# Two-layer diffusion backbone on eight cores: adaLN vectors on VectorE, feed-forward seams reordered, and other edges of the passes

## The chip, the cores and the metric

The kernel runs on all 8 cores of one Trainium2 chip. The time is device microseconds (us) of the slowest core; the three executions before the change gave 3063.31, 3065.48 and 3479.92, median 3065.48. The cores share no data while they run: each holds 2560 columns of the problem, 256 context tokens and 2304 latent tokens (half of one batch element and a halo), and computes both layers for them. Matmuls run on TensorE (PE), elementwise work on VectorE (DVE), ScalarE (ACT) and GpSimd (POOL); POOL's queue also issues all weight transfers, and SyncE's queue (SP) those of the activations, the tables and the output.

## The reference

Each of two layers is a half-step SwiGLU feed-forward (FFN1), a token mixing (pooling beside windowed attention), and a second feed-forward (FFN2). Ahead of each stands an RMSNorm, scaled and shifted by vectors that one linear map, adaLN, makes from the conditioning vectors `c` (latent columns) and `c_ctx` (context columns); a third vector gates what is added back.

```python
def norm_modulate(x, g, shift, scale):
    return rmsnorm(x, g) * (1 + scale) + shift
def swiglu(n, w_in, w_out):
    a, b = jnp.split(n @ w_in, 2, axis=-1)
    return (jax.nn.silu(a) * b) @ w_out
...
for l in range(DEPTH):                        # DEPTH 2, D_MODEL 1024, D_FF 2816, N_MOD 9
    mx = (jax.nn.silu(c) @ w_mod[l] + b_mod[l]).reshape(B, N_MOD, 1, D_MODEL)
    mc = (jax.nn.silu(c_ctx) @ w_mod[l] + b_mod[l]).reshape(N_MOD, D_MODEL)
    h = h + 0.5 * mx[:, 2] * swiglu(norm_modulate(h, norm_ffn1[l], mx[:, 0], mx[:, 1]), ...)
    ...                                       # the same for the context stream with mc
    h = h + mx[:, 5] * mix_latent(norm_modulate(h, norm_mix[l], mx[:, 3], mx[:, 4]), ...)
    h = h + 0.5 * mx[:, 8] * swiglu(norm_modulate(h, norm_ffn2[l], mx[:, 6], mx[:, 7]), ...)
return rmsnorm(h, norm_final)
```

## The kernel before

**Data.** The residual stream stays in on-chip memory for the whole run as `hT`, f32, 128 partitions x 8 channel blocks x 2560 columns. Everything else shares an arena (`arena` in the profile) that the feed-forward and the mixing lay out anew, so a transfer for the one can have to wait for the last reader of the other. `ps` is PSUM, eight banks of 128x512 f32.

**Order.** No scheduler decides the order. `S.op`, `S.mm` and `S.dma` append instructions to an engine's queue in the order in which the Python code calls them, and each queue runs in that order; `S` adds the semaphore waits from the keys in `reads` and `writes`. An instruction that waits holds up all that is behind it on its engine. Every matmul stands on line 125 (all of a group but the last) or 123 (the last of a group), every transfer on line 143.

**A feed-forward** (`ffn`) runs over two column segments of 1280 columns or fewer, each in subtiles of 512, 512 and 256 (or what is left). The *in-pass* has 22 slots `j`: `in_load(j)` brings 512 KB of weights (`wab`, three buffers), then for each subtile 16 matmuls, a Silu on ACT (L525) and a product on DVE (L527) that writes block `j` of `g`. The *out-pass* has 8 steps `d`: `wo_load(d)` brings 704 KB (`wo`, two buffers), then for each subtile 22 matmuls and a residual update on DVE (L486). What lies where one pass ends and the next begins is called a seam here.

**Side work.** `interleave(main, side)` hangs the norm of the next segment (`seg_norm`) or of the mixing's first tile (`mix_tail`) between the steps of the out-pass, a fixed number (rounded up) after each until none is left. A norm of one tile is eight squares (ACT L407, or POOL L410), each followed at once by a matmul with ones that sums it, then two activations for the reciprocal root (L421, L423), then eight products (DVE L449) and eight modulations (ACT L451). `mix_tail` puts the mixing's weight loads (`mix_loads`: `win` in two parts, `cmask`, `bandT`) behind the first step.

**adaLN.** A layer has 72 chunks of `wmod`, 256 KB each (9 vectors of 8 chunks). `mod_chunk` loads one into one of three buffers and multiplies it with the two conditioning vectors in 8 matmuls of 128x2; after 8 chunks `mod_finish` adds the bias (DVE L362). The first two vectors of layer 0 are needed at once and are loaded at the start (`wx`, sixteen buffers); the other 56 chunks of layer 0 hang as `extra` on the slots of its FFN1, two to a slot, and all 72 of layer 1 on the slots of layer 0's FFN2.

**The start** (`l0_first`) loads columns 0 to 511, whose norm holds both context and latent columns and so makes two modulations for each block (16 in all), then the sixteen chunks, then the other columns; the first three slots run over tile 0, then tile 1, then tile 2, each normed just ahead.

**The end** (`last_out`) runs the last out-pass tile by tile, so every `wo` is loaded once for each tile; the final norm of a tile (L860, three `ofin` buffers, output transfers `outT`) hangs on the steps of the next, and that of the last 512 columns comes behind all of it.

**The mixing** (`mix`) has five tiles of 512 columns. Tile `t` is normed (`mix_norm`) beside the attention of the tile before; tile 0 by `mix_tail`. Tile 0's turn has no attention yet: projections of tile 0 in PSUM banks 6 and 7 (evacuated by ACT L623 and DVE L625), the folding of two weight matrices (DVE L629), and the norm of tile 1, which the projections of tile 1 wait for. The last turn hangs the norm of FFN2's first segment between its steps, with squares on POOL.

## Time and profile before

| | us |
|---|---|
| median of three executions | 3065.48 |
| the profiled execution, its own time | 3067.6 |
| its span, first to last instruction of the slowest core | 3066.0 |
| PE busy | 2732.9 (89%) |
| DVE, ACT, POOL busy | 850.7, 823.9, 380.4 |
| layer 0: start to first FFN matmul / FFN1 / mixing / FFN2 | 60.9 / 668.3 / 326.2 / 611.2 |
| last out-pass / what is left behind it | 123.2 / 12.3 |

All of it is of the slowest core, number 5, and the other seven are within 20 us. The granted TensorE clock is a share of full speed: 1.00 is 2.4 GHz and 0.50 is 1.2 GHz; a mean between them is a mixture of the two levels. In a row, `[4.37 <-ACT arena L407]` says that the engine had been idle for 4.37 us before it, and that an ACT instruction of line 407 ended the wait.

### The profile page before, as it was taken

The numbers are of one execution on the slowest core, as the hardware profiler recorded it, in microseconds if no ns is written. First come the engines' busy times: TensorE is split into PE (matmuls) and PEld (weight loads), VectorE is DVE, ScalarE is ACT, GpSimd is POOL, SyncE is SP. The second block draws the span as 40 slices with busy tenths as digits, with TensorE's granted clock in tenths as the row PEclk, the third lists the DMA queues.
The fourth block names the chain that finished last, engine by engine and source line by source line (L and its number), as shares of the span: only waits on it lengthen the run. The fifth ranks groups of instructions, "written<-read, shape, count | busy, mean of one in ns | idle before, by whom it ended". The sixth has DMA issues, their size and how long they took to land.

```text
span 3066.0 us, 46528 instructions; the slowest of 8 cores (3046.5 to 3066.0 us)
## 1 busy us (share of the span) xinstructions
PE 2732.9 (89%) x16792; PEld 1403.1 (46%) x16792; DVE 850.7 (28%) x1535; ACT 823.9 (27%) x1322; POOL 380.4 (12%) x564
## 2 busy tenths in 40 slices
PE   3799999978788799999999999999778879999986
PEld 1355455534344355555544554555334444444432
DVE  1211221212555411222122222222134552122122
ACT  3312311111554611311132113112124552131121
POOL 1111011002221211001100000000023120000000
PEclk9899999989899899999999999999889989999998
DMA  9366256352000266445633332343520004534466
GB/s 213 54 104 107 48 86 107 65 91 55 8 8 9 33 110 108 79 69 99 117 65 57 62 67 44 63 69 69 96 47 15 7 1 77 85 57 79 76 130 138
DMA packets 74650, 220.18 MB, mean 72 GB/s; under 512 B 9152, under 2 KB 14016, under 8 KB 73920
## 3 DMA queue, kind: packets, MB, share of 16 engines
q0 software_dynamic: 62048, 193.10, 37.6%
q1 hardware_dynamic: 12384, 24.11, 2.5%
q8 instruction: 145, 2.38, 0.3%
q14 instruction: 73, 0.60, 0.1%
HBM read 401.86 MB, written 8.39 MB: 134 GB/s over the span
## 4 chain that ended last, share of the span: by engine, by line
PE 81%; DMA 6%; ACT 4%; issue 4%; DVE 4%; POOL 1%; DVEq 0%; ACTq 0%; POOLq 0%; SPq 0%
PE ps L125 72%; PE ps L123 10%; DMA arena<-wo 2%; ACT arena L451 1%; DVE arena L449 1%; DMA arena<-wab 1%; ACT arena L723 1%; DMA arena<-wmod 1%; DMA outT<-arena 1%; DVE arena L625 1%; DVE arena L486 0%; POOL arena L143 0%; ACT arena L407 0%; POOL arena L410 0%; DVE arena L750 0%
## 5 line engine op out<-in xcount | busy, mean ns | idle before, releaser
L125 PE MATMUL ps<-arena 128*128 128x512 bf16 (+6 forms) x14661 | 2574.2, 321 | 228.8 <-DMA arena<-wo 43.5
L125 PEld LDWEIGHTS ps<-arena 128*128 128x128 bf16 x14661 | 1239.7, 99 | 1377.0 <-issue 373.8
L123 PE MATMUL ps<-arena 128*128 128x512 bf16 (+6 forms) x2131 | 668.0, 338 | 91.9 <-ACT arena L407 71.4
L527 DVE TENSOR_TENSOR arena<-arena,ps 128x512 bf16<-128x512 f32 (+2 forms) x484 | 291.8, 603 | 1176.6 <-PE ps L123 1135.5
L525 ACT ACTIVATE arena<-ps 128x512 f32<-128x512 f32 (+2 forms) x484 | 256.2, 529 | 1177.9 <-PE ps L123 1173.7
L486 DVE SCALAR_TENSOR_TENSOR arena<-ps,arena 128x512 f32<-128x512 f32 (+3 forms) x288 | 175.1, 619 | 694.6 <-PE ps L123 694.2
L123 PEld LDWEIGHTS ps<-arena 128*128 128x128 bf16 (+1 forms) x2131 | 206.6, 99 | 273.2 <-issue 138.6
L451 ACT ACTIVATE arena<-arena 128x512 bf16<-128x512 f32 (+3 forms) x296 | 198.8, 707 | 228.1 <-DVE arena L449 226.4
L143 POOL DMA_DIRECT2D arena<-wab x176 | 94.0, 536 | 791.6 <-PE ps L123 790.8
L723 ACT ACTIVATE arena<-ps 128x1024 bf16<-128x1024 f32 x167 | 161.8, 1027 | 48.6 <-PE ps L123 41.4
L449 DVE TENSOR_TENSOR arena<-arena 128x512 f32<-128x512 f32 (+3 forms) x296 | 159.4, 563 | 53.8 <-ACT arena L451 26.5
L143 POOL DMA_DIRECT2D arena<-wmod x144 | 76.7, 539 | 567.8 <-PE ps L123 557.4
L143 POOL DMA_DIRECT2D arena<-wo x72 | 38.1, 531 | 771.2 <-PE ps L123 762.7
L407 ACT ACTIVATE arena<-arena 128x512 bf16<-128x512 f32 (+2 forms) x184 | 90.5, 562 | 148.7 <-DVE arena L486 67.4
L410 POOL TENSOR_TENSOR arena<-arena 128x512 bf16<-128x512 f32 (+2 forms) x104 | 107.3, 1055 | 96.0 <-PE ps L123 95.7
L652 POOL TENSOR_TENSOR arena<-arena 128x512 bf16<-128x512 f32 (+2 forms) x50 | 57.9, 1159 | 336.1 <-DVE arena L651 308.5
L625 DVE CAST arena<-ps 128x512 bf16<-128x512 f32 (+2 forms) x94 | 62.1, 672 | 38.2 <-PE ps L123 34.1
L421 ACT ACTIVATE arena<-ps,arena 128x512 f32<-128x512 f32 (+3 forms) x36 | 23.1, 643 | 172.5 <-PE ps L123 171.0
L726 DVE TENSOR_TENSOR arena<-arena 128x1024 bf16<-128x1024 bf16 x64 | 49.0, 765 | 70.9 <-ACT arena L723 70.9
L645 ACT CAST arena<-ps 128x512 bf16<-128x512 f32 (+2 forms) x50 | 27.1, 543 | 142.1 <-PE ps L123 142.1
L646 DVE TENSOR_TENSOR arena<-ps,arena 128x512 f32<-128x512 f32 (+2 forms) x50 | 31.8, 635 | 81.2 <-ACT arena L645 66.8
L421 ACT ACT_TABLE_LOAD x11 | 14.1, 1283 | 110.7 <-PE ps L123 110.7
(29 smaller groups left out, 174.1 us busy)
## 6 DMA issues: line engine op xcount, KB each, us to landing
arena<-wab POOLq DMA_DIRECT2D x176, 512.0 KB, 6.3
arena<-wo POOLq DMA_DIRECT2D x72, 704.0 KB, 7.0
arena<-wmod POOLq DMA_DIRECT2D x144, 256.0 KB, 6.5
outT<-arena SPq DMA_DIRECT2D x32, 256.0 KB, 6.2
arena<-xT SPq DMA_DIRECT2D x8, 640.0 KB, 19.5
arena<-wout POOLq DMA_DIRECT2D x4, 1024.0 KB, 11.3
arena<-xT SPq DMA_DIRECT2D x8, 384.0 KB, 28.6
arena<-win POOLq DMA_DIRECT2D x2, 1536.0 KB, 13.2
```

Source lines behind the costliest of these rows:

```text
L123: self.ops["pe"].append(lambda e, l=l, r=r, o_i=o_i, st_i=st_i, sp_i=sp_i: e.matmul(o_i, l, r, start=st_i, stop=sp_i, skip_group_check=sha ...
L125: self.ops["pe"].append(lambda e, l=l, r=r, o_i=o_i, st_i=st_i, sp_i=sp_i: e.matmul(o_i, l, r, start=st_i, stop=sp_i, skip_group_check=sha ...
L143: self.ops[eng].append(lambda e: e.dma_start(out=out, in_=in_).then_inc(h, 16))
L407: S.op("act", lambda e: e.activation(sqr[si][:, 0:n], hT[:, k, c0:c0 + n], AF.Square), reads=hkeys(k, c0, n), writes=[("sq", si)])
L410: S.op(sq, lambda e: e.tensor_tensor(sqr[si][:, 0:n], hT[:, k, c0:c0 + n], hT[:, k, c0:c0 + n], ALU.mult), reads=hkeys(k, c0, n), writes=[ ...
L449: S.op(eng, lambda e: e.tensor_tensor(tmp[:, 0:m], hT[:, k, a:a + m], rstd[:, off:off + m], ALU.mult), reads=hkeys(k, a, m) + [("rstd",)], ...
L451: S.op("act", lambda e: e.activation(dst(k, off, m), tmp[:, 0:m], AF.Identity, bias=modraw[:, shift_i * 8 + k, t:t + 1], scale=Amod[:, i_n ...
L486: S.op("dve", lambda e, a=a, m=m, t=t, o2=o2: e.scalar_tensor_tensor(hT[:, d, a:a + m], pst[1][:, o2:o2 + m], gate[:, i_norm, d, t:t + 1], ...
L525: S.op("act", lambda e: e.activation(sa_s[pi][:, 0:n], pa[pi][:, 0:n], AF.Silu), reads=[BK[pi]], writes=[("sa", pi)])
L527: S.op("dve", lambda e: e.tensor_tensor(gTb[:, j, off:off + n], sa_s[pi][:, 0:n], pb[pi][:, 0:n], ALU.mult), reads=[("sa", pi), BK[2 + pi] ...
L625: S.op("dve", lambda e: e.tensor_copy(dst, src), reads=reads, writes=writes)
L723: S.op("act", lambda e: e.activation(PT[pi], p, AF.Exp, scale=0.125), reads=pk, writes=[("PT", pi)])
```

## The change

**adaLN.** All chunks but the sixteen of the start leave TensorE. `wmod` is laid out in DRAM so that a chunk is 128 output rows of 1024 numbers; a chunk is two DVE instructions (`scalar_tensor_tensor`, 128x1024 bf16, one for each conditioning vector) that multiply it with a row `scb` of Silu(c), replicated over the partitions, and sum into one number for each partition. The row comes from a new 1 MB input `cB` and lies in a fourth `wab` buffer, so three remain while such work runs and four otherwise. Each task first issues the load of the *next* chunk, then sums its own; tasks are spread evenly over the slots (60 entries over 40, 75 over 44).

**Seams.** In a norm, six squares are issued ahead (`early`), and `norm_chain` issues those of the next tile between the modulations of the one before. `interleave` spreads side work evenly and leaves none behind the last step. The first two `wo` of an out-pass are issued at slots 19 and 20 of the in-pass. The mixing's loads hang on three steps of the out-pass.

**Mixing.** The out-pass ahead of it norms its tiles 0 and 1, tile 0 into `nTt0`, which shares its place with `pooled` and `aot`; those two moved to where the first two `wab` buffers lie. Tile 0's turn projects over six PSUM banks and norms nothing.

**Start.** Columns 512 to 1023 (latent alone) come first; four slots run over tile 1, 2, 0, with squares on POOL issued early, and a modulation product covers the whole tile.

**End.** All eight `wo` of the last out-pass have buffers of their own (`wol`); it runs over 512, 384 and 128 columns, and the last 128 leave in one transfer.

```diff
+        NWAB = 4
+        wab_s = [alloc(BF16, [2, 8, 128], dma=True, key=("wab", i)) for i in range(NWAB)]
...
+        scb = A.view(sa_off - 4096, BF16, [2, 1024])
+        S.place(("scb",), sa_off - 4096, 4096)
...
+        wol = list(wo_s)
+        for i in range(6):
+            wol.append(A.view(PH2 + 5632 * i, BF16, [NJ, 128]))
+            S.place(("wol", i + 2), PH2 + 5632 * i, 5632)
...
+        pooled = parts(BF16, [4, 512], "pooled")
+        aot = parts(BF16, [4, 512], "aot")
+        nTt0 = A.view(pos[0] - 8192, BF16, [8, 512])
+        for k in range(8):
+            S.place(("nTt0", k), pos[0] - 8192 + 1024 * k, 1024)
...
+            def load(idx):
+                i = held[idx] = cnt["wm"] % NWM
+                cnt["wm"] += 1
+                S.dma("pool", None, wm_s[i], wmod[l, idx], writes=[("wm", i)])
...
+            def sums(idx):
+                i = held.pop(idx)
+                for t in range(2):
+                    S.op("dve", lambda e, t=t: e.scalar_tensor_tensor(
+                        junk, wm_s[i], 1.0, scb[:, t, :], ALU.mult, ALU.mult, accum_out=modraw_l[par][:, idx, t:t + 1]),
+                        reads=[("wm", i), ("scb",)], writes=[("tmp", 1), ("modraw", par, idx // 8)])
+                if idx % 8 == 7:
+                    mr = modraw_l[par][:, idx - 7:idx + 1, :]
...
+            def task(n):
+                if n == 0:
+                    load(idxs[0])
+                if n + 1 < len(idxs):
+                    load(idxs[n + 1])
+                sums(idxs[n])
+
+            return [lambda n=n: task(n) for n in range(len(idxs))]
...
+            if early:
+                return ([lambda k=k: sq_op(k) for k in range(NSQ)],
+                        [lambda k=k: (sq_step(k), k + NSQ < 8 and sq_op(k + NSQ)) for k in range(8)] + [fin])
             for k in range(8):
...
+
+            steps = list(norms[0][0])
+            for i, (_, sums, mods) in enumerate(norms):
+                steps += sums
+                nxt = list(norms[i + 1][0]) if i + 1 < len(norms) else []
+                for k, f in enumerate(mods):
+                    steps.append(f)
+                    if k < len(nxt):
+                        steps.append(nxt[k])
+            return steps
...
-        def interleave(main, side):
-            side = list(side)
-            nm = max(len(main), 1)
-            per = (len(side) + nm - 1) // nm
-            for st in main:
+        def interleave(main, side, at={}):
+
+            nm = len(main) - 1
+            for i, st in enumerate(main):
                 st()
-                for _ in range(per):
-                    if side:
-                        side.pop(0)()
-            while side:
-                side.pop(0)()
+                for f in at.get(i, ()):
+                    f()
+                if i < nm:
+                    for f in side[i * len(side) // nm:(i + 1) * len(side) // nm]:
+                        f()
...
                 def in_load(j):
-                    slot = cnt["ab"] % 3
+                    slot = cnt["ab"] % nw
...
-                first = 0
+                first, nw = 0, nwab
                 if si == 0 and late:
-                    first = 3
+                    nw = NWAB
+                    first = NWAB
...
-                                st()
+                    for i, (sti, pre, rest) in enumerate(late):
+                        off, n = sts[sti]
                         for j in range(first):
                             in_step(j, slots[j], sti, off, n)
+                            if j == first - 2 and i + 1 < len(late):
+                                for st in late[i + 1][1]:
+                                    st()
+                        if i + 1 < len(late):
+                            for st in late[i + 1][2]:
+                                st()
+                    cnt["ab"], nw = 0, nwab
+                ahead = []
                 for j in range(first, NJ):
                     slot = in_load(j)
+                    if j >= NJ - 3 and len(ahead) < 2:
+                        ahead.append(wo_load(len(ahead)))
                     for sti, (off, n) in enumerate(sts):
                         in_step(j, slot, sti, off, n)
-                    for _ in range(per):
...
+                    at = si * NJ + j - first0
+                    for ex in extra[at * len(extra) // nslots:(at + 1) * len(extra) // nslots]:
+                        ex()
...
+                        def step(d=d, sti=sti, off=off, n=n):
+                            if sti == 0 and d not in slots:
+                                slots[d] = wo_load(d)
+                            out_step(d, sti, off, n, wo_s[slots[d]], ("wo", slots[d]))
+                        main.append(step)
+                interleave(main, *(tail(len(main)) if lastseg else (seg_norm(l, i_norm, *segs[si + 1]),)))
...
+            return [lambda: S.dma("pool", None, wkvu, win[l, :, :, 0:WKV], writes=[("wkvu",)]),
+                    lambda: S.dma("pool", None, wq, win[l, :, :, WKV:WCOLS], writes=[("wq",)]),
+                    lambda: S.dma("pool", None, cm, cmask, writes=[("cm",)]),
+                    lambda: S.dma("pool", None, band, bandT, writes=[("band",)])]
...
+            curp["par"] = l % 2
+            norms = [norm_steps(0, 512, 1, lambda k, o2, m: nTt0[:, k, o2:o2 + m], lambda k: [("nTt0", k)], early=True),
+                     norm_steps(512, 512, 1, lambda k, o2, m: nTt[:, k, o2:o2 + m], lambda k: [("nTt", k)], early=True)]
+            ld = mix_loads(l)
+            return norm_chain(norms), {nmain // 8: [ld[0]], 3 * nmain // 8: [ld[1]], 5 * nmain // 8: ld[2:]}
...
                 else:
                     ast = a_steps(t)
-                    if t + 1 < 5:
+                    if t == 0:
+                        pbank["l"] = [6, 7, 0, 1, 2, 3]
+                    elif t + 1 < 5:
...
+        def last_out(sts, c0, sn, l, f, ahead, out_step):
+
+            assert len(ahead) == 2
+            wk = [(wol[i], ("wo", i)) for i in ahead]
+            for d in range(2, 8):
+                S.dma("pool", None, wol[d], wo[l, f, d].rearrange("p (j c) -> p j c", j=NJ), writes=[("wol", d)])
+                wk.append((wol[d], ("wol", d)))
+            pend = []
...
+            cuts = [(0, 0, 512), (1, 512, 384), (1, 896, 128)]
+            for ci, (sti, off, n) in enumerate(cuts):
+                a = c0 + off
+                if ci == 2:
+                    rs = rstd_steps(a, n, 7, own=True)
+                else:
+                    rs, outs = fin_steps(a, n, 6 + (ci + 1) % 2)
                 for d in range(8):
-                    out_step(d, sti, off, n, wo_load(d))
...
+                    if ci == 2 and d:
+                        rs[d - 1]()
+                if ci < 2:
+                    pend = rs[0] + rs[1] + outs
...
+                for k in range(8):
+                    S.op("dve", lambda e, k=k: e.scalar_tensor_tensor(
+                        oc[:, k, :], hT[:, k, a:a + n], gf[:, k:k + 1], rstd[:, 0:n], ALU.mult, ALU.mult),
+                        reads=hkeys(k, a, n) + [("gf",), ("rstd",)], writes=[("oc", k)])
+                evs.append(S.dma("sp", "d_oc", outT[:, :, a - NCTX:a - NCTX + n], oc, reads=[("oc", k) for k in range(8)]))
...
+            norms = seg_norms(0, 0, 0, 1280, "pool")
+            first = norm_steps(512, 512, 0, lambda k, o2, m: nTb[:, k, 512 + o2:512 + o2 + m], lambda k: [("nT", k, 1)], early=True)
+            for fs in first[:2]:
+                for f in fs:
+                    f()
+            chunks = {}
+            for m in (1, 0):
+                for c in range(8):
+                    chunks[8 * m + c] = mod_load_chunk(0, 8 * m + c)
+            x_load(1024, 256, after=[chunks[5][0]])
+            x_load(0, 512)
+            c_load()
+            for m in (1, 0):
...
+            for f in first[2]:
                 f()
-            extra = mod_tasks(0, [2]) + [lambda: mod_gate(0, 0)] + mod_tasks(0, [4, 3, 5, 7, 6, 8])
-            extra += [lambda: mod_derive(0, 1), lambda: mod_derive(0, 2)]
-            ffn(0, 0, 0, S0, extra=extra, tail=lambda: mix_tail(0), late=[a + b for a, b in rn[1:]])
+            late = [(1, [], []), (2, norms[2][0] + norms[2][1], norms[2][2]), (0, norms[0][0] + norms[0][1], norms[0][2])]
+            extra = mod_tasks(0, [2, 4, 3, 5, 7, 6, 8])
+            extra[7:8] = [extra[7], lambda: mod_gate(0, 0)]
+            extra = [c_rows] + extra + [lambda: mod_derive(0, 1), lambda: mod_derive(0, 2)]
+            ffn(0, 0, 0, S0, extra=extra, tail=lambda nm: mix_tail(0, nm), late=late, nwab=3)
...
         def l0_ffn2():
             mod_load(1)
+            c_load()
+            c_rows()
             extra = mod_tasks(1, list(range(9))) + [lambda i=i: mod_derive(1, i) for i in range(3)]
-            ffn(0, 1, 2, S1, extra=extra, tail=lambda: seg_norm(1, 0, *S1[0]))
...
```

**The queue of POOL in the in-pass of layer 0's FFN1.** Before, with `wab` the slot weights, `wmod` the adaLN chunks, and in brackets what each transfer waits for:

```order
L143 DMA arena<-wab 128x2048 [waits d_wab_0]
L143 DMA arena<-wmod 128x1024 [waits d_wm_0,s_pe]
L143 DMA arena<-wmod 128x1024 [waits d_wm_1,s_pe]
L143 DMA arena<-wab 128x2048 [waits d_wab_1]
L143 DMA arena<-wab 128x2048 [waits d_wab_2]
L143 DMA arena<-wmod 128x1024 [waits d_wm_2,s_pe]
```

The same queue of the changed kernel, some slots on:

```order
L143 DMA arena<-wmod 128x1024 [waits d_wm_0,s_dve]
L143 DMA arena<-wmod 128x1024 [waits d_wm_1,s_dve]
L143 DMA arena<-wab 128x2048 [waits d_wab_1,s_pe]
L143 DMA arena<-wmod 128x1024 [waits d_wm_2,s_dve]
L143 DMA arena<-wab 128x2048 [waits d_wab_2,s_pe]
L143 DMA arena<-wmod 128x1024 [waits d_wm_0,s_dve]
```

The chunk loads now wait for DVE (`s_dve`) where they waited for TensorE, and a `wab` load stands behind them in the queue.

**The same queue at the seam from FFN1 of layer 0 into its mixing.** Before:

```order
L143 DMA arena<-wab 128x2048 [waits d_wab_0,s_pe]
L143 DMA arena<-wab 128x2048 [waits d_wab_1,s_pe]
L143 DMA arena<-wo 128x2816 [waits d_wo_0]
L143 DMA arena<-win 128x8x768 [waits s_act,s_pe]
L143 DMA arena<-win 128x8x512 [waits d_wab_0,d_wab_1]
L143 DMA arena<-cmask 128x512 [waits d_wm_0]
L143 DMA arena<-bandT 128x2304 [waits s_act,s_dve]
L143 DMA arena<-wo 128x2816 [waits d_wo_1]
L143 DMA arena<-wo 128x2816 [waits d_wo_0,s_pe]
```

And now:

```order
L143 DMA arena<-wo 128x2816 [waits d_wo_1]
L143 DMA arena<-wab 128x2048 [waits d_wab_0,s_pe]
L143 DMA arena<-win 128x8x768 [waits s_act,s_pe]
L143 DMA arena<-wo 128x2816 [waits d_wo_0,s_pe]
L143 DMA arena<-wo 128x2816 [waits d_wo_1,s_pe]
L143 DMA arena<-win 128x8x512 [waits d_wab_2,d_wab_3,s_dve]
L143 DMA arena<-wo 128x2816 [waits d_wo_0,s_pe]
```

Two `wo` now stand ahead of the mixing's weights (the first of them a few rows higher up), and those weights lie between later `wo` loads.

**The same queue where layer 0's mixing ends and FFN2 begins.** Before, with L410 the squares of FFN2's norm and L652 a step of the mixing's last turn:

```order
L652 TENSOR_TENSOR arena<-arena 128x384 [waits s_dve] x4
L410 TENSOR_TENSOR arena<-arena 128x512 [waits s_pool,s_pe] x16
L410 TENSOR_TENSOR arena<-arena 128x256 [waits s_pool,s_pe] x8
L143 DMA arena<-wab 128x2048 [waits d_wab_2,d_cs_0,d_cs_1]
L143 DMA arena<-wmod 128x1024
```

And now (L463 and L729 are the same steps):

```order
L729 TENSOR_TENSOR arena<-arena 128x384 [waits s_dve] x4
L463 TENSOR_TENSOR arena<-arena 128x512 [waits s_pool,s_pe] x16
L463 TENSOR_TENSOR arena<-arena 128x256 [waits s_pool,s_pe] x8
L143 DMA arena<-wab 128x2048 [waits d_wab_1,s_pe,s_dve]
L143 DMA arena<-wmod 128x1024 [waits d_band,d_psc,s_act]
```

The first `wab` load now also waits for TensorE and DVE, whose last uses of `pooled` and `aot` lie in that buffer's place.

## Rows read from the trace of the kernel before

**Rows 1.** The page: the chain that ended last, share of the span by engine.
```profile
PE 81%; DMA 6%; ACT 4%; issue 4%; DVE 4%; POOL 1%; DVEq 0%; ACTq 0%; POOLq 0%; SPq 0%
```
**Rows 2.** Windows: us, busy of PE PEld DVE ACT POOL, clock, DMA share, GB/s.
```profile
0.00:60.90 60.90, 10.13 (x136) 5.70 (x137) 7.97 (x25) 18.21 (x29) 10.37 (x23) 1.00 1.00 202
60.90:132.10 71.20, 48.14 (x225) 23.17 (x226) 15.95 (x28) 31.97 (x53) 2.65 (x5) 0.83 0.35 83
729.20:779.50 50.30, 32.09 (x151) 13.41 (x148) 19.77 (x32) 15.28 (x24) 17.00 (x17) 0.80 0.27 56
1055.40:1666.60 611.20, 583.43 (x3793) 312.64 (x3794) 138.96 (x279) 139.32 (x259) 68.64 (x130) 0.98 0.53 90
2249.40:2291.90 42.50, 24.13 (x132) 11.20 (x129) 15.84 (x31) 13.40 (x23) 14.77 (x17) 0.76 0.34 65
2930.50:3053.70 123.20, 93.66 (x386) 38.35 (x384) 28.10 (x41) 22.33 (x39) 7.40 (x14) 0.93 0.65 127
3053.70:3066.00 12.30, 0.00 (x0) 0.00 (x0) 6.36 (x10) 1.32 (x2) 0.00 (x0) 0.60 0.62 234
```
**Rows 3.** Waits of PE, 132 to 2800 us: total us, times, longest.
```profile
PE ps L125 <- DMA arena<-wo: 37.4, 2, 19.5
PE ps L123 <- ACT arena L407: 32.0, 9, 4.4
PE ps L125 <- DVE arena L362: 7.4, 7, 1.3
PE ps L123 <- DVE arena L629: 6.1, 2, 3.6
```
**Rows 4.** Timeline, POOL, a slot without side work: start, us, engine, line, operation.
```profile
578.91 0.53 POOL L143 DMA_DIRECT2D arena<-wab  x1 [8.12 <-PE ps L123]
```
**Rows 5.** Timeline around one slot's two adaLN chunks, three engines.
```profile
205.71 0.32 PE L125 MATMUL ps<-arena 128*128 128x2 bf16 x7
205.98 0.42 DVE L527 TENSOR_TENSOR arena<-arena,ps 128x256 bf16<-128x256 f32 x1 [1.06 <-PE ps L123]
206.44 1.67 PE L125 MATMUL ps<-arena 128*128 128x512 bf16 x7
```
**Rows 6.** Groups on DVE by form: busy us, mean ns of one, idle before.
```profile
L486 DVE SCALAR_TENSOR_TENSOR arena<-ps,arena 128x512 f32<-128x512 f32 x160 | 119.8, 750 | 500.5 <-PE ps L123 500.4
L486 DVE SCALAR_TENSOR_TENSOR arena<-ps,arena 128x256 f32<-128x256 f32 x88 | 40.3, 480 | 174.4 <-PE ps L123 174.4
L726 DVE TENSOR_TENSOR arena<-arena 128x1024 bf16<-128x1024 bf16 x64 | 49.0, 765 | 70.9 <-ACT arena L723 70.9
```
**Rows 7.** Transfers issued in 140:300, 1065:1260 and 1680:1850: KB, median us to landing.
```profile
arena<-wab POOLq DMA_DIRECT2D x16, 512.0 KB, 6.1
...
arena<-wab POOLq DMA_DIRECT2D x20, 512.0 KB, 8.3
...
arena<-wab POOLq DMA_DIRECT2D x18, 512.0 KB, 5.1
```
**Rows 8.** Timeline, PE at the seam between FFN1's segments, layer 0.
```profile
331.24 0.58 PE L123 MATMUL ps<-arena 128*128 128x512 bf16 x1 [4.37 <-ACT arena L407]
331.61 6.79 PE L125 MATMUL ps<-arena 128*128 128x512 bf16 x21
```
**Rows 9.** Timeline, POOL and PE at the seams into the two mixings.
```profile
612.70 4.70 PE L125 MATMUL ps<-arena 128*128 128x512 bf16 x21
615.16 1.76 POOL L143 DMA_DIRECT2D arena<-win  x2 [26.47 <-issue]
...
643.61 6.08 PE L125 MATMUL ps<-arena 128*128 128x512 bf16 x21 [17.98 <-DMA arena<-wo]
...
2171.10 6.91 PE L125 MATMUL ps<-arena 128*128 128x512 bf16 x21 [19.46 <-DMA arena<-wo]
```
**Rows 10.** Timeline, PE at the first slot of layer 0's FFN2.
```profile
1057.45 1.67 PE L125 MATMUL ps<-arena 128*128 128x512 bf16 x7 [2.06 <-DVE arena L449]
```
**Rows 11.** Timeline, PE at the start: the sixteenth chunk.
```profile
47.62 0.32 PE L125 MATMUL ps<-arena 128*128 128x2 bf16 x7 [2.79 <-DMA arena<-wmod]
```

More of the change, by code:

```diff
@@ L428, in rstd_steps @@
             steps.append(fin)
-            if ahead:
-                return [lambda k=k: sq_op(k) for k in range(min(8, NSQ))], steps
             return steps
@@ L635, in fold @@
                         evac(wf[:, g, 512 * hf:512 * (hf + 1)], p, [pk], [("wf",)])
-            nk = [("nTt", k) for k in range(8)]
             def rope(src, sk, n, o, dst, dkey):
@@ L660, in a_steps @@
                 hold = {}
+                nTc, nname = (nTt, "nTt") if t else (nTt0, "nTt0")
+                nk = [(nname, k) for k in range(8)]
                 def cs_load():
@@ L682, in u_step @@
                     p, pk = proj()
-                    S.mm(p, [(nTt[:, k, tb * 128:(tb + 1) * 128], wkvu[:, k, 0:512]) for k in range(8)], reads=[("wkvu",)] + nk, writes=[pk])
+                    S.mm(p, [(nTc[:, k, tb * 128:(tb + 1) * 128], wkvu[:, k, 0:512]) for k in range(8)], reads=[("wkvu",)] + nk, writes=[pk])
                     i = (b0 + tb) % NRING
@@ L898, in l0_first @@
             curp["par"] = 0
-            sts = subtiles(1280)
-            rn = [norm_steps(off, n, 0, lambda k, o2, m, off=off: nTb[:, k, off + o2: off + o2 + m],
-                             lambda k, sti=sti: [("nT", k, sti)], split=True) for sti, (off, n) in enumerate(sts)]
-            for f in rn[0][0]:
-                f()
-            bufs = [(m, [(8 * m + c, mod_load_chunk(0, 8 * m + c, wide=True)) for c in range(8)]) for m in (1, 0)]
-            for m, chunks in bufs:
-                for idx, (key, buf) in chunks:
-                    mod_mm(idx, key, buf)
+            norms = seg_norms(0, 0, 0, 1280, "pool")
@@ new lines, in l0_first @@
+            first = norm_steps(512, 512, 0, lambda k, o2, m: nTb[:, k, 512 + o2:512 + o2 + m], lambda k: [("nT", k, 1)], early=True)
[10 more added lines that the diff above has]
+            for m in (1, 0):
+                for c in range(8):
+                    mod_mm(8 * m + c, *chunks[8 * m + c])
```

207 lines of the change are left out of this document (97 added, 110 removed).

## The prediction, made before the changed kernel had run

> **What bounds the kernel now.** I read the page's chain first: 81% of the chain that ended last is TensorE, 6% transfers, 4% each ACT and DVE [rows 1]. Then the windows by stage, to see where TensorE is not busy: within a feed-forward it is busy for 583 of 611 us at a clock of 0.98 [rows 2], so an in-pass is bound by matmuls, and what can be won lies at the edges: the start, the seams, the first turn of each mixing, the end. The waits of TensorE name those edges [rows 3], and the timeline puts each in its place. The reader is to see two things there: how long TensorE stood, and that matmuls behind a stand of some us run slower (21 matmuls take 6.08 to 6.91 us instead of 4.70 [rows 8, 9]). So a healed wait gives back more than itself.
>
> All terms go against the profiled execution's own 3067.6 us, which is 2.1 above the median of the three runs shown.
>
> **1. adaLN leaves TensorE: +54.** Between the last matmul of one slot and the first of the next, two chunks take 205.71 to 206.44, so 0.365 us a chunk [rows 5]; 128 chunks are 47 us. With them go seven waits for the bias add, 7.4 us [rows 3].
>
> **2. The slot weights come late: -125.** The queue of POOL shows what takes its place. A chunk's load waits until DVE has summed the chunk three before it, and the next slot's `wab` load stands behind it. Those sums are queued on DVE behind the products of the slot just ended. So the weights of slot j+1 cannot be issued when slot j-2 frees their buffer, as now (the issue at 578.91 is the only work of POOL in a slot and lands long before use [rows 4]), but only after the sums that follow slot j-1. The steps after that slot's last matmul:
> - sums start 0.8 us later (205.60 to 206.40, behind the product of 0.42 [rows 5]);
> - one chunk is two instructions of 128x1024. The nearest row by operation takes 480 ns for 256 and 750 for 512 columns [rows 6], so 270 for each 256 more and 1.29 us for 1024; two and 0.2 between are 2.8 us. The bound from below is the bf16 product of 1024 at 765 ns [rows 6], 1.7 a chunk; from above 3.1, if the sum's writing adds 0.15 to each;
> - issue of the chunk load and of `wab`: 0.7;
> - landing: 6.1 beside the same chunk loads in FFN1, 8.3 in FFN2, 5.1 where none run [rows 7]; then 0.25 to the matmul.
>
> So the weights are usable X after that end: 0.8+2.8+0.7+6.1+0.25 = 10.6 if one chunk holds them up, 13.4 if two. A slot of 1280 columns lasts 8.12+0.53 = 8.65 us [rows 4], one of 1152 columns nine tenths, 7.79. As slot j+1 starts X after the end of slot j-1 and lasts 8.65, two slots take X+8.65 in place of 17.3. In layer 0's FFN1, 60 entries over 40 slots alternate one and two, and X is 10.6: (10.6+8.65)/2-8.65 = 0.98 a slot, 39 us. In its FFN2, 75 over 44, four slots in ten are held up by two chunks; with a landing of 6.5 (nearer FFN1's, as a waiting queue spreads the loads) X is 11.0 and 13.8, mean 12.1: 1.73 a slot of 1280 and 2.16 of 1152, over 22 each 86 us. Together 125. From below (1.7 a chunk, landing 5.1) FFN1 loses nothing and FFN2 22; from above (3.1 and 8.3) the two lose 226. DVE itself does not become the bound: products of 1.8 and two chunks of 5.6 us fit into 8.65.
>
> One rule of the Trainium skill bears on the 2.8: "VectorE: DVE Perf Modes", section "Two Vector instructions with no wait between them", has an instruction that also writes its accumulator count as two, the operation and the accumulator's reading. No run shows this yet; by it the chunk would be nearer the 3.1, X 0.3 to 0.6 larger, and the time, as an estimate, some 16 us later. The sum goes by 2.8.
>
> **3. Seams between passes: +45.** Nine waits for squares are 32.0 us [rows 3]: a square starts only when its turn comes, and the sum behind it holds the next step's matmuls. Six squares ahead cover them. Behind the wait of 4.37 us the next 21 matmuls take 6.79 instead of 4.70 [rows 8, 9]; with 1.8 for each of nine that is 16. I leave 3 for a first square that still waits for the last residual update. The seams' squares and modulations are as many as before, beside matmuls.
>
> **4. `wo` ahead of the mixing's weights: +41.** In both seams into a mixing, the second `wo` stands behind four loads (2.5 MB and more) and TensorE waits 17.98 and 19.46 us; behind that 21 matmuls take 6.08 and 6.91 [rows 9]: 37.4+1.4+2.2. Now two `wo` are there from slots 19 and 20. The mixing's loads still lie between later `wo`, but one at a time, and each `wo` has a step of 11.9 us (two subtiles of 4.70 and a half one, with their last matmuls) to land in: that cover hides them.
>
> **5. First turn of the mixing: +36.** TensorE is idle for 50.30-32.09 = 18.2 and 42.50-24.13 = 18.4 us there [rows 2]. The norm of tile 1 moves into the out-pass (16 squares and modulations beside matmuls; its eight sums cost as much there), six banks take the evacuations off the path. What stays is the fold's wait, 6.1 in both [rows 3]. That leaves 30.5, and some 5.5 for a clock of 0.80 and 0.76 [rows 2] that rises.
>
> **6. First weights of each FFN2: -12.5.** The first `wab` load now waits for the mixing's last use of `aot`, that is its last output matmul, and no norm work covers it: 5.1 to 6.5 of landing [rows 7] for a present pause of 2.06 [rows 10], and about 2 of slow matmuls each: twice 6.
>
> **7. Start: +19.** The sixteenth chunk is used at 47.62 [rows 11], with memory at 202 GB/s until then [rows 2]: some 9.5 MB. Tile 1 (2.1 MB) and the chunks (4.2 MB) alone would be there at 31; I take 37, since columns 1024 to 1279 come in between. From there to the first matmul at 60.90 it is 13.3 for sixteen half modulations; eight whole ones take about 9: 46. The late tiles then cover four slots as the window to 132.10 does, in 66 instead of 71.2, as squares go ahead but tile 0 keeps its double modulations: done at 112.6.
>
> **8. End: +30.** 123.2+12.3 = 135.5 us now [rows 2]. PE's 93.66 busy at a clock of 0.93 are 87 at full speed; I add 7 for the final norm's outputs, whose three buffers wait for transfers, and 11 for the last 128 columns: 105. Bounds 15 and 45.
>
> Sum: 54-125+45+41+36-12.5+19+30 = 87.5, so 2980.1, and 2978 against the median.
>
> **The rivals.** About 2% (61 us: below 3004 or above 3127) is what a measurement of this kernel can tell from no change.
> - *A, as summed: 2978*, its own range 2930 to 3020 by the bounds of terms 2 and 8.
> - *B, the sums hold up no weights* (chunk 1.7, landing 5.1): 22 in place of 125, 2875. For it speaks the 765 ns row; against it, that this row is another operation. The Trainium skill's "Vector Engine (DVE) Microarchitecture Reference", section 5.1, lists doubled 16-bit throughput for copies, casts, tensor-scalar and tensor-tensor operations, not for this one: by that B falls. No run here shows it yet.
> - *C, weights land at FFN2's 8.3 in all adaLN slots*: X1 12.8, X2 15.6; 83+125 = 208, so 3061. For it, the chunk loads are as many; against, the held-up queue starts each `wab` behind a small load.
> - *E, the seams are not healed* (squares ahead fill ACT's queue, which also has the mods): term 3 is lost, 3023.
> - *D, slower: the clock falls after each slot pause.* Pauses of 2 to 4 us cost 1.4 to 2.2 more at the seams [rows 8, 9]; if each of 84 late slots did this, at 1.9 it is 160 more, 3138. Against it: term 2's pauses are mostly 1 to 3 us, and the seven of up to 1.3 for the bias add [rows 3] lie in passes that run at 0.98 overall [rows 2]. It decides from about 1.8 a slot on.
>
> **Chances.** A 0.57, B 0.16, C 0.14, E 0.08, D 0.05. The likeliest gives 2978. The range is 2890 to 3062: all of A and E, most of C, some of B. Faster by over 2%: most of A, B and a little of E, 0.70; within 2%: C, the rest of A and E, 0.25; slower: D, 0.05.
>
> **What would show it.** In the changed profile: no matmul of 128x2 behind the start; 256 DVE sums near 1.29 us; waits of TensorE for `wab` of 90 to 130 us in the two adaLN in-passes, 1 to 3 us each, at full clock (term 2; none of them is B, twice as much C, a clock below 0.9 there D). No wait for squares at the seams, none of 18 us for `wo`. A first mixing turn of some 32 us. One wait of about 6 us for `wab` at the start of each FFN2. A first feed-forward matmul near 46 us, and about 105 us from the last out-pass to the end. Term 2 would be most wrong if a load does not wait as the queue order says, or if the sums run at another speed; a prediction more than 60 us off has its cause there or in the end.

## The result, and the profile after

The changed kernel takes 3019.7 us in the median of six executions; against runs of the kernel before on the same chip the ratio is 0.9849 (95% interval 0.9833 to 0.9864), so 1.5% faster. Forecast were 2978 and 2.9%: the time lies in the forecast range of 2890 to 3062, the gain is about half of the one forecast, and the change is within the 2% where more than 2% was called likelier. The profiled execution's span went from 3066.0 to 3013.4 us, 52.6 less; the sum of the prediction was 87.5. In some executions of any of these kernels the cores of one die run at a lower clock; without these the median is 3018.5, and the ratios and the times below are of executions without this.

The chain that ended last and the waits of TensorE over the whole span, in the changed kernel (who waited for whom: us in total, times, longest):

```profile
PE 75%; DMA 10%; issue 6%; DVE 5%; ACT 3%; POOL 1%; DVEq 0%; ACTq 0%; POOLq 0%; SPq 0%
```

```profile
PE ps L125 <- DMA arena<-wab: 132.9, 54, 9.9
...
PE ps L125 <- ACT arena L508: 30.1, 3, 13.7
PE ps L123 <- ACT arena L460: 27.9, 12, 7.2
...
PE ps L123 <- DVE arena L708: 7.6, 2, 4.2
```

TensorE's share of the chain fell from 81% [rows 1], that of transfers rose from 6 to 10%. Of the waits of [rows 3] only that of the fold is left (L708 now). No line for `wo` or for the bias add remains, the waits for squares (L460) lie at the start (23.4 us) and behind the last out-pass, and one new line is larger than any that went: 132.9 us for `wab`. Windows of the changed kernel (us, busy of PE PEld DVE ACT POOL, clock, DMA share, GB/s): the start, FFN1's second in-pass (but for its first 6 us), FFN2's two in-passes in layer 0, a plain in-pass of layer 1, and the end.

```profile
0.00:49.58 49.58, 10.14 (x136) 5.71 (x137) 6.71 (x17) 15.21 (x21) 11.53 (x25) 1.00 0.99 171
...
402.00:612.60 210.60, 191.66 (x1029) 100.67 (x1028) 113.19 (x192) 33.66 (x65) 26.43 (x50) 0.98 0.53 93
...
1030.80:1273.70 242.90, 206.13 (x1057) 105.36 (x1058) 123.67 (x209) 35.26 (x68) 30.13 (x57) 0.94 0.56 92
...
1376.00:1608.50 232.50, 188.08 (x1043) 91.61 (x1042) 121.36 (x214) 32.21 (x67) 28.54 (x54) 0.90 0.53 88
...
1700.00:1889.00 189.00, 189.00 (x1051) 102.68 (x1050) 39.39 (x67) 36.64 (x70) 10.57 (x20) 1.00 0.34 59
2911.50:3013.40 101.90, 84.99 (x569) 47.84 (x567) 37.06 (x65) 24.65 (x50) 3.17 (x6) 0.96 0.46 126
```

A plain in-pass runs without a gap at full clock. The two of FFN2 that carry adaLN stand for 36.8 and 44.4 us and run at 0.94 and 0.90 of the clock. Before, the same two ran at 1.00:

```profile
1057.40:1266.00 208.60, 201.81 (x1358) 112.73 (x1359) 40.91 (x76) 37.80 (x71) 31.13 (x59) 1.00 0.62 106
1377.00:1564.00 187.00, 182.01 (x1313) 97.19 (x1312) 38.81 (x87) 33.39 (x66) 26.42 (x50) 1.00 0.61 103
```

To see where the 52.6 us come from, I laid the same products and residual updates of DVE side by side in both timelines (for example the 256-column product of an in-pass's first and last slot) and took the lengths between them:

| stretch | before | after | change | in the prediction's sum |
|---|---|---|---|---|
| start to the end of slot 4 | 141.0 | 125.6 | -15.4 | -19 |
| four in-passes with adaLN, first to last slot | 729.1 | 838.5 | +109.4 | +71 (-54 and +125) |
| five seams between feed-forward passes | | | -56.4 | -45 |
| both mixings with the seams around them | | | -57.0 | -64.5 (-41, -36, +12.5) |
| last out-pass and what follows | 135.0 | 101.6 | -33.4 | -30 |
| sum | | | -52.8 | -87.5 |

One line carries the miss: the in-passes with adaLN are 38 us longer than forecast. The other four together are 4 us better than their terms.

### The profile page after: what moved, and what is told of

The parts are those of the page before. It is cut to its first block, busy times and chain, and to the rows that moved or that the text cites. A ratio compares the mean times of both kernels' runs of the same rounds, so it can differ in the third digit from the quotient of the medians.

```text
span 3013.4 us, 45742 instructions; the slowest of 8 cores (2994.7 to 3013.4 us)
## 1 busy us (share of the span) xinstructions
PE 2698.7 (90%) x15952; PEld 1382.4 (46%) x15952; DVE 1151.5 (38%) x2007; ACT 831.6 (28%) x1334; POOL 374.0 (12%) x556
## 4 chain that ended last, share of the span: by engine, by line
PE 75%; DMA 10%; issue 6%; DVE 5%; ACT 3%; POOL 1%; DVEq 0%; ACTq 0%; POOLq 0%; SPq 0%
PE ps L125 66%; PE ps L123 9%; DMA arena<-wab 8%; DVE arena L429 2%; ACT arena L802 1%; DMA arena<-wmod 1%; ACT arena L508 1%; DMA outT<-arena 1%; DVE arena L704 1%; DVE arena L504 0%; POOL arena L463 0%; POOL arena L143 0%; ACT arena L722 0%; DVE arena L829 0%; DVE arena L553 0%
## 5 line engine op out<-in xcount | busy, mean ns | idle before, releaser
L125 PE MATMUL ps<-arena 128*128 128x512 bf16 (+5 forms) x13933 | 2549.7, 330 | 258.4 <-DMA arena<-wab 132.9
L125 PEld LDWEIGHTS ps<-arena 128*128 128x128 bf16 x13933 | 1219.3, 99 | 1405.8 <-issue 410.6
L123 PE MATMUL ps<-arena 128*128 128x512 bf16 (+6 forms) x2019 | 642.8, 348 | 46.8 <-ACT arena L460 27.9
L429 DVE SCALAR_TENSOR_TENSOR arena<-arena 128x1024 bf16<-128x1024 bf16 x256 | 313.1, 1223 | 18.7 <-DVE arena L429 0.9
L123 PEld LDWEIGHTS ps<-arena 128*128 128x128 bf16 (+1 forms) x2019 | 196.1, 99 | 215.6 <-issue 81.3
L508 ACT ACTIVATE arena<-arena 128x512 bf16<-128x512 f32 (+3 forms) x296 | 201.7, 707 | 258.2 <-DVE arena L504 253.6
L802 ACT ACTIVATE arena<-ps 128x1024 bf16<-128x1024 f32 x167 | 161.6, 1028 | 52.8 <-PE ps L123 39.1
L460 ACT ACTIVATE arena<-arena 128x512 bf16<-128x512 f32 (+3 forms) x192 | 99.6, 555 | 149.6 <-PE ps L123 116.0
L463 POOL TENSOR_TENSOR arena<-arena 128x512 bf16<-128x512 f32 (+2 forms) x104 | 104.6, 1029 | 143.5 <-PE ps L123 101.5
L729 POOL TENSOR_TENSOR arena<-arena 128x512 bf16<-128x512 f32 (+2 forms) x50 | 57.9, 1159 | 330.1 <-DVE arena L728 289.2
L474 ACT ACTIVATE arena<-ps,arena 128x512 f32<-128x512 f32 (+3 forms) x37 | 23.4, 633 | 171.6 <-PE ps L123 161.7
## 6 DMA issues: line engine op xcount, KB each, us to landing
arena<-wout POOLq DMA_DIRECT2D x4, 1024.0 KB, 12.1
```

The source lines that it names most:

```text
L123: self.ops["pe"].append(lambda e, l=l, r=r, o_i=o_i, st_i=st_i, sp_i=sp_i: e.matmul(o_i, l, r, start=st_i, stop=sp_i, skip_group_check=sha ...
L125: self.ops["pe"].append(lambda e, l=l, r=r, o_i=o_i, st_i=st_i, sp_i=sp_i: e.matmul(o_i, l, r, start=st_i, stop=sp_i, skip_group_check=sha ...
L429: S.op("dve", lambda e, t=t: e.scalar_tensor_tensor(junk, wm_s[i], 1.0, scb[:, t, :], ALU.mult, ALU.mult, accum_out=modraw_l[par][:, idx, ...
L460: S.op("act", lambda e: e.activation(bufs[si][:, 0:n], hT[:, k, c0:c0 + n], AF.Square), reads=hkeys(k, c0, n), writes=[(name, si)])
L463: S.op(sq, lambda e: e.tensor_tensor(bufs[si][:, 0:n], hT[:, k, c0:c0 + n], hT[:, k, c0:c0 + n], ALU.mult), reads=hkeys(k, c0, n), writes= ...
L508: S.op("act", lambda e, off=off, m=m, t=t: e.activation(dst(k, off, m), tmp[:, off:off + m], AF.Identity, bias=modraw[:, shift_i * 8 + k, ...
```

## The experiments

**Order of the queue, loads and sums unchanged.** The slot weights are asked for two slots ahead of their use and so stand ahead of the chunk loads. The theory: a chunk's load waits on POOL's queue for a DVE sum, and the slot weights wait behind it. The queue's own waits in FFN2 of the changed kernel (1030 to 1610 us) say so:

```profile
POOL arena L143 <- DVE arena L429: 363.1, 58, 32.4
```

The rival was that two streams of transfers share the memory and land late in any order.

```diff
+                held_ab = {}
                 for j in range(first, NJ):
-                    slot = in_load(j)
+                    for j2 in range(j, min(j + nw, NJ)):
+                        if j2 not in held_ab:
+                            held_ab[j2] = in_load(j2)
+                    slot = held_ab[j]
```

> The changed kernel, with each slot's weight load put into POOL's queue ahead of the chunk loads that wait for DVE's sums (two slots ahead of its use, which its three buffers allow); the loads, the sums and the matmuls are the same. Theory (a chunk load that waits for a sum holds the slot weights behind it): the waits of TensorE for wab fall from 132.9 us to the 17 of the two feed-forward starts, the slow matmuls behind them go too, slots of 1280 and 1152 columns are 8.65 and 7.8 us again, and the time is about 2856 (3020 less the 164 by which the slots are longer now). Rival 1 (the weights land late because two streams of transfers share the memory): the order changes little, within 30 us of 3020. Rival 2 (DVE's sums stand ahead of the products that free PSUM): waits for L601 take the place, about 2930.

Measured: 2863.5 us, 0.935 of the kernel before (0.9333 to 0.9367). The waits of TensorE over the whole span of this kernel:

```profile
PE ps L125 <- DMA arena<-wab: 18.9, 2, 10.4
...
PE ps L125 <- DVE arena L601: 8.1, 4, 2.5
```

The two waits left are the starts of the two FFN2. The weights of the four in-passes land no faster to speak of (medians of 5.4 to 7.0 us from issue, 6.2 to 7.0 in the changed kernel), so the memory was not what made them late: they were asked for late. Rival 2 exists, but is worth 8 us and not 70.

**adaLN back on TensorE,** with the rest of the change in place:

```diff
...
+            S.dma("pool", None, buf, wmod[l, idx].rearrange("p (k c) -> p k c", k=8), writes=[("wm", i)])
+            mod_mm(idx, ("wm", i), buf)
...
-            return [lambda n=n: task(n) for n in range(len(idxs))]
...
```

> The changed kernel with the adaLN chunks back on TensorE, eight matmuls of 128x2 for each, everything else as changed. Theory: the four in-passes that carry adaLN go back to their lengths before the change, which sum to 118 us less: about 2902. Rival (the in-passes are longer for another reason, the buffers' new places or the clock): the time rises by the 54 us of the returning matmuls and bias waits, to about 3074.

Measured: 2913.1 us, 0.9513 of the kernel before (0.9492 to 0.9533). So this part of the change alone costs some 105 us, near the +109.4 that the table gives the in-passes, and all the others together gain some 150. With the queue's order mended the same part gains some 50 (2913.1 to 2863.5), near the 54 that its removal from TensorE was forecast to give.

**Half the sum, and half the sum with half the load.** These ask what the delay is made of; both leave out half of the adaLN map.

```diff
...
-                        junk, wm_s[i], 1.0, scb[:, t, :], ALU.mult, ALU.mult, accum_out=modraw_l[par][:, idx, t:t + 1]),
+                        junk[:, 0:512], wm_s[i][:, 0:512], 1.0, scb[:, t, 0:512], ALU.mult, ALU.mult, accum_out=modraw_l[par][:, idx, t:t + 1]),
...
```

> The changed kernel with each adaLN sum over the first 512 of its 1024 products, so that half of the map is left out; loads and order are the same. A sum then takes some 0.65 us instead of 1.22 and a chunk 1.6 instead of 2.8. Theory: the weights are usable 1.2 us earlier after a slot's end (2.4 where two chunks hold them up), the pauses fall from 116 to about 55 us, hardly any is long enough for slow matmuls behind it, and the time is about 2910. Rival (late landing, not the sums): about 3005 to 3020. If slow matmuls followed any pause, whatever its length: about 2950.

Measured: 2974.0 us, 0.9719 of the kernel before (0.9698 to 0.9739), with 105.2 us of waits for `wab`, some 86 of them outside the two starts. That is less than half the gain expected. The sums came nearly as expected, 690 ns for the 650 assumed, and a chunk every 1.6 us (their group: busy us, mean ns):

```profile
L429 DVE SCALAR_TENSOR_TENSOR arena<-arena 128x512 bf16<-128x512 bf16 x256 | 176.6, 690 | 18.7 <-DVE arena L429 0.9
```

The landing did not, as the transfers issued in this kernel's second in-pass of FFN2 (1340:1560) show:

```profile
arena<-wab POOLq DMA_DIRECT2D x20, 512.0 KB, 7.8
```

In the two in-passes of FFN2 the weights land in 7.2 and 7.8 us, where the changed kernel has 6.2 and 7.0; in those of FFN1 they do not land later. Shorter sums issue two chunk loads and a `wab` load closer together; that this is why the last one lands later is likely, but not shown. To ask it, I halved the chunk's load as well:

```diff
...
-                S.dma("pool", None, wm_s[i], wmod[l, idx], writes=[("wm", i)])
+                S.dma("pool", None, wm_s[i][:, 0:512], wmod[l, idx][:, 0:512], writes=[("wm", i)])
...
```

> As e3_half_sums, and each chunk's load brings only the 512 numbers that are summed, 128 KB instead of 256, so that half of the map is left out again. In e3_half_sums the pauses fell less than expected (87 us left in the in-passes instead of 55), and the slot weights behind two chunk loads took 8 to 9 us to land. Theory (what is left there is the chunk loads' own transfer ahead of the slot weights): wab lands in about 5.3 us, weights are usable 8.7 us after a slot's end (10.5 where two chunks hold them up), pauses fall to about 30 us, time about 2890. Rival (the landing does not depend on the chunk's size): within 15 us of e3_half_sums, 2973.

Measured: 2958.2 us, 0.9652 of the kernel before (0.9593 to 0.971, which overlaps the interval of the run above), with 74.1 us of waits for `wab` and these transfers in its FFN2's second in-pass (1340:1560):

```profile
arena<-wab POOLq DMA_DIRECT2D x18, 512.0 KB, 6.7
```

Here it lands 1.1 us earlier than with half the sums alone, and in FFN2's first in-pass 1.2 earlier, but in FFN1's first one 1.4 later (7.3 for 5.9). The time of the slowest core hides a part of the gain: some 25 us of it are a slow stretch in layer 1, where no adaLN runs (last section). The four in-passes by themselves take 827 to 839 us on the eight cores of the changed kernel, 781 to 795 with half the sums, 747 to 772 with half the loads too. So the chunk's size counts, which speaks against the rival, but for some 30 us and not for the 83 expected. The reason is an estimate: a landing of 5.7 us, the shortest median of these runs, 1.6 of sums and some 1.5 for their start and the issues are longer than a slot of 7.8 or 8.65 us. Half the sums gave 44 us, half the loads with them some 60; the place of a load in the queue gave 155.

**The first weights of FFN2.** On top of the mended queue:

```diff
+                if si == 0 and f == 1:
+                    cnt["ab"] = 2
```

> As e1_wab_ahead, and each FFN2 begins with the third wab buffer, which does not lie where pooled and aot were. Theory (the first weights wait for the last output matmul of the mixing): the waits of 9.9 and 7.3 us at the two starts go, with the slow matmuls behind them: about 18 us less than e1_wab_ahead, 2838. Rival: the second slot's load still waits for that matmul and lands too late for its 8.65 us, so that the wait only moves: 2850 to 2856.

Measured: 2849.6 us, 0.9305 of the kernel before (0.929 to 0.9319), 14 less than without it. No wait for `wab` is left in its list, so the rival, by which the wait only moves, did not happen. This version beats both kernels clearly.

**The five seams between feed-forward passes undone,** in the changed kernel, each square again just ahead of its sum, and the side work in equal batches from the front:

```diff
...
-            return norm_chain(seg_norms(l, i_norm, c0, sn, sq))
...
+                steps += norm_steps(
...
+                    per = (len(side) + len(main) - 1) // len(main)
...
```

> The changed kernel with the seams between feed-forward passes as before: each square issued when its turn comes, side work in equal batches from the front of the out-pass. The seams into the mixing and the norm inside the mixing stay as changed. Theory: the five seams lose what the traces show them to have won, 56 us by their lengths: about 3076; the waits for squares (L460) rise by some 30 us. The prediction's own term was 45: 3065. Rival (the seams got shorter by what lies around them, the weights that are there earlier): below 3040.

Measured: 3077.9 us, 1.0045 of the kernel before (1.0029 to 1.0061), 59 slower than the changed kernel. The waits for squares, in the same list:

```profile
PE ps L123 <- ACT arena L460: 63.4, 21, 7.3
```

That is 35.5 more than the 27.9 with the seams as changed. Slow matmuls make up most of the rest: over the five seams TensorE is busy 21 us longer for the same matmuls, at a clock of 0.94 to 0.98, where the changed kernel has 1.00 and no wait in any of them. The table's 56 is borne out.

**No `wo` ahead of the out-pass:**

```diff
-                    if j >= NJ - 3 and len(ahead) < 2:
+                    if by_tile is not None and lastseg and j >= NJ - 3 and len(ahead) < 2:
```

> The changed kernel without the two out-pass weights issued at slots 19 and 20 (the last out-pass keeps them); the mixing's loads stay spread over three steps. If spreading those loads was what took the waits of 18 and 19.5 us away, the time stays within 10 us of 3020 where no sums hold the queue, and the first weights of the three out-passes behind adaLN work land late, 5 us each at most: 3020 to 3035. Rival (the loads ahead did it): waits for wo of 15 us and more come back at the seams into the mixing, 3050 and more.

Measured: 3019.7 us, 0.9872 of the kernel before (0.9836 to 0.9908), 1 us from the changed kernel. Its TensorE waits for `wo` for 6.9 us in all, 4.7 at the longest. So the waits of 18 and 19.5 us [rows 3, 9] do not come back without the loads ahead, which are worth nothing that can be measured. What remains as the cure is the spreading of the mixing's loads. That is by exclusion: no run put them in one place again.

**The start,** on top of the best version:

```diff
-                            if j == first - 2 and i + 1 < len(late):
+                            if j == first - 3 and i + 1 < len(late):
                                 for st in late[i + 1][1]:
...
+                            if j == first - 2 and i + 1 < len(late):
+                                for st in late[i + 1][2]:
```

> As e5_both, with the sums and modulations of the next late tile at the start called one slot earlier, ahead of the last matmuls of the tile before. Theory: TensorE's waits of 7.4 and 13.75 us for the modulations shrink by one slot's matmuls each (about 3.4 for the tile of 256, 1.7 for tile 0, whose predecessor is the short one), with some of the slow matmuls behind them: about 2842 against 2850. Rival (the modulations wait for POOL's squares or for the activations' tables in any order): no change.

Measured: 2845.5 us, 0.9285 of the kernel before (0.9263 to 0.9308), some 4 us better, with an interval that overlaps that of the version it is built on, so a gain is not shown. The longest wait for the modulations falls only from 13.8 to 12.1, and tile 0's sixteen half modulations fill most of it:

```profile
86.97 9.58 ACT L508 ACTIVATE arena<-arena 128x256 bf16<-128x256 f32 x16 [1.29 <-DVE arena L504]
...
96.80 3.14 PE L125 MATMUL ps<-arena 128*128 128x512 bf16 x7 [12.11 <-ACT arena L508]
```

## Why the prediction was right in its parts and wrong in its sum

**Term 1** was right: over plain slots of 8.65 and 7.79 us, the four in-passes spent 55 us more before the change (mostly 9.4 a slot instead of 8.65, and so on), against 54 forecast; and with the queue's order mended, the runs with and without adaLN on TensorE differ by some 50.

**Term 2, the mechanism and the pauses,** was right. One of these slots in the changed kernel, in FFN2's second in-pass (start, us, engine, line, operation, idle before):

```profile
1406.45 0.53 POOL L143 DMA_DIRECT2D arena<-wmod  x1 [13.32 <-DVE arena L429]
1407.36 1.23 DVE L429 SCALAR_TENSOR_TENSOR arena<-arena 128x1024 bf16<-128x1024 bf16 x1
...
1409.13 0.53 POOL L143 DMA_DIRECT2D arena<-wmod  x1 [2.14 <-DVE arena L429]
1409.68 0.53 POOL L143 DMA_DIRECT2D arena<-wab  x1
...
1417.05 3.15 PE L125 MATMUL ps<-arena 128*128 128x512 bf16 x7 [6.31 <-DMA arena<-wab]
```

The slot whose sums these are ended near 1402.9, where DVE's next sum starts at 1403.35; two chunks hold the queue, and the weights are used 14.1 us after that end, where the prediction had 13.8. That it is so near is in part luck: 6.7 us to the issue for 7.1, and 7.4 from there to the use for 6.75. The sum's price was right too, by the groups of the changed kernel:

```profile
L429 DVE SCALAR_TENSOR_TENSOR arena<-arena 128x1024 bf16<-128x1024 bf16 x256 | 313.1, 1223 | 18.7 <-DVE arena L429 0.9
...
L429 DVE DVE_READ_ACCUMULATOR arena<-arena 128x1 f32 x256 | 21.1, 83 | 0.0
```

1223 ns against 1.29 us forecast, and a second instruction of 83 ns behind each; two chunks follow each other in 2.67 us, for the 2.8 of the sum. The Trainium skill's "VectorE: DVE Perf Modes", section "Two Vector instructions with no wait between them", counts such an operation as two instructions; the trace agrees, with 83 ns for the second where the prediction's upper bound had 150. Rival B fell with these rows: 690 ns for 512 and 1223 for 1024 columns are 1.04 ns for each further element, like the 1.05 of the f32 rows of this operation, which read PSUM (480 and 750 ns [rows 6]): no gain from 16 bits shows. The Trainium skill's "Vector Engine (DVE) Microarchitecture Reference", section 5.1, lists doubled 16-bit throughput for copies, casts, tensor-scalar and tensor-tensor operations, and not for this one; the trace agrees.

The pauses of TensorE for `wab` inside the four in-passes are 15.8, 18.7, 36.8 and 44.4, together 115.7 us against 125 forecast: 34.5 of 39 in FFN1, 81.2 of 86 in FFN2. But the in-passes lost 164 us over plain slots (109.4 more than the 55 of before).

**The step that failed is the price of a pause.** Term 2 let the matmuls behind a pause run at full clock, and rival D was put aside because "term 2's pauses are mostly 1 to 3 us". That was an average over two slots, and the prediction's own working allows another course: a slot starts X after the end of the last but one, so if the first two slots follow each other without a pause, one of every two has no pause at all and the other has all of it. In FFN2's second in-pass slots indeed alternate for the most part, 7.8 and 12 to 17 us long, with pauses of 3.6 to 6.9 us, as long as the 4.37 behind which [rows 8] had already shown slow matmuls. Rival D also read its rows wrongly: they show no "pauses of 2 to 4 us" that cost 1.4 to 2.2. The pauses of [rows 8, 9] are 4.37, 17.98 and 19.46 us, and the one of 2.06 in [rows 10] is followed by matmuls at full speed. In the changed kernel, seven matmuls of 512 columns behind pauses of several lengths:

```profile
246.35 1.67 PE L125 MATMUL ps<-arena 128*128 128x512 bf16 x7 [1.55 <-DMA arena<-wab]
...
1052.95 2.94 PE L125 MATMUL ps<-arena 128*128 128x512 bf16 x7 [2.06 <-DMA arena<-wab]
...
1133.41 1.67 PE L125 MATMUL ps<-arena 128*128 128x512 bf16 x7 [3.44 <-DMA arena<-wab]
...
1462.24 3.15 PE L125 MATMUL ps<-arena 128*128 128x512 bf16 x7 [6.86 <-DMA arena<-wab]
```

All pauses here below 1.9 us are followed by 1.67 us, the full clock; all from 3.5 us up by 2.7 to 3.15; between 1.9 and 3.5 both occur. The granted clock says why: the 3 us behind a pause of 6.31 and the 1.65 us behind one of 1.55, as windows of their own, have the lower level, 0.50, and full speed:

```profile
1417.05:1420.00 2.95, 2.95 (x8) 1.02 (x9) 0.00 (x0) 0.00 (x0) 1.06 (x2) 0.50 0.78 103
...
246.35:248.00 1.65, 1.65 (x8) 0.78 (x9) 1.35 (x4) 0.00 (x0) 0.00 (x0) 1.00 0.07 12
```

The windows give the sum: in 1030.8 to 1273.7 TensorE is busy for 206.1 us with 22 slots of 8.65, 190.3, so 15.8 are slowness alone, and the excess of 164 less the pauses of 115.7 is 48 for all four. Rival D had the right mechanism at a price of 160 for 84 slots; the trace shows 48, as only 21 of the 80 slots counted here have slow matmuls behind their pause. With 48 in the sum, -87.5 becomes -39.5; the pauses were 9 us shorter than forecast, and the other terms 4 us better, which makes up the rest of the 52.6.

**Term 3** was too low by 11: squares ahead took away all the waits at the seams, the slow matmuls behind them too, and the run without them is 59 slower. Rival E fell.

**Term 4** was near in size: by DVE's residual updates, the two out-passes ahead of the mixings are 17.8 and 19.5 us shorter, 37 for the 41. Of the reason given only half can hold: not the two loads ahead, by the run without them, and so the mixing's loads one at a time.

**Terms 5 and 6** came to -57 for -64.5 with term 4. Term 5 was right: from the last residual update to the first product of tile 0's attention, the first turns take 32.0 and 26.1 us for 51.2 and 43.1, which is 36 less. So term 6 was too low. The first `wab` of FFN2 in layer 0 was issued at 1021.48 and used at 1030.82:

```profile
1030.82 3.15 PE L125 MATMUL ps<-arena 128*128 128x512 bf16 x7 [9.94 <-DMA arena<-wab]
```

The 1 MB of `cB` and three chunks were issued in the same microseconds, and the prediction's 5.1 to 6.5 of landing did not count them; that they made the load late is likely, but not tested. In layer 1, with no such company, the wait was 7.3. The two are 17.3 us where the prediction saw 2.06 each before, and the run that avoids both gained 14.

**Term 7** had the first feed-forward matmul at 46 (it is at 49.58) and the late tiles at 66 (67 by the same marks); **term 8** had 105 and it is 101.9.

Rival C did not happen either: the median landing in the four changed in-passes is 6.2 to 7.0, not 8.3.

## What to carry to other kernels

A transfer queue that runs in order turns a wait of one load into a wait of all loads behind it: when a consumer moves to a slower or busier engine, look at what is queued behind its loads, and put the loads that the busiest engine needs ahead of those that wait. Here the place of one kind of load in a queue was worth 155 us, more than all five seams. A late delivery that repeats does not spread evenly: ask in which slot its whole length falls, and price the slow matmuls behind a pause of that length, not of the mean. Side work that leaves TensorE pays only what it took there (some 50 of 54 us), and only when what feeds it is kept out of the way.

## What the runs showed of the hardware that I had not expected

Halving a sum of 1024 products to 512 took 1223 ns to 690; a straight line through the two leaves 157 ns that do not depend on the length (an estimate from these two sizes).

The slow matmuls behind a pause do not have a sharp edge in these traces: of two pauses of 2.09 us in the changed kernel one was followed by 1.67 us for the seven matmuls and the other by 2.52, and behind 3.44 us there was once the full clock.

The clock can also stay down where TensorE does not pause. In the run with half sums and half loads, the first in-pass of layer 1's FFN2, which carries no adaLN, took 173.8 us on core 2 and 176.8 on core 3, against 148.1 to 148.5 on the other six cores and on all cores of the changed kernel. The same 120 us of core 2 and then of core 0 (columns as in the windows above):

```profile
2460.00:2580.00 120.00, 119.17 (x448) 49.71 (x457) 19.27 (x28) 17.35 (x29) 7.43 (x14) 0.81 0.38 62
...
2460.00:2580.00 120.00, 120.00 (x557) 54.41 (x556) 24.09 (x35) 20.93 (x35) 9.02 (x17) 1.00 0.49 82
```

TensorE waits for nothing in either stretch, and the granted clock is 0.81 and 1.00. Ahead of it TensorE had paused for 6.4 us on cores 2 and 3 and for 6.6 us on core 0, so the pause alone does not tell them apart. This stretch is 25 of the 37 us by which core 2 took longer than core 0 (2956.4 and 2919.2). Why the clock stayed down was not tested and stays open.
